# A hybrid attention layer on eight cores: order of the exponentials, of the weight rounding and of the first transfers

### What does this kernel compute?

```python
h = rmsnorm(x, norm_pre_w)
dq, dk, dv, gq, gk, gv, g_lr, mq, gate = split(h @ w_in)          # (1024, 2048) @ (2048, ...)
a = dilated_attention(dq * HEAD_DIM ** -0.5, dk, dv, rel_bias)    # 12 heads, softmax over masked keys
    # logits = q @ k.T + bias;  mx = max(logits);  p = exp(logits - mx);  o = p @ v / sum(p)
o_gla = gla_attention(gq, gk, gv, log_sigmoid(g_lr @ w_gla_gate2 + b) / 16, gla_norm_w)
o_mem = memory_attention(mq, rmsnorm(mem, mem_norm_w), w_mem_kv)
mix = concat(a, o_gla, o_mem)
x = x + rmsnorm((mix * silu(gate)) @ w_out, norm_post_w)
```

### What was edited?

1. In a dilated head the exponential of the 704 keys comes first. The 64 twin columns, which had an exponential of their own ahead of it, are now copied from its result. TensorE waits for the copy only before it turns the second group of blocks. The exponentials of the second head stand at step 7 rather than 5.
2. At the end of `dv0`, `dv1` and `dv2` ScalarE rounds one, one and two units of weights after it has evacuated the first bank of values; before, it rounded one unit ahead of all banks of `dv0` to `dv2`.
3. The gate product of round 7 stands at the first unit of `o2` rather than at the last of `dk5`.
4. The rest of the first columns of x (`xta`, 640 of 768 tokens) is loaded by SyncE's queue, right behind the first weights, and no longer by ScalarE's.
5. After the first unit TensorE makes six more products of ones.

```diff
@@ -138,7 +138,7 @@
     return out + o3[:O3_FIRST] + o0[-1:] + o1[-1:] + o2[-1:] + o3[O3_FIRST:]
 
 
-WARM = 14
+WARM, WARM_BETWEEN = 14, 6
 MIX_ORDER = [b for b in range(N_DIL // 2, KT)] + [b for b in range(N_DIL // 2)]
 ROUNDS = [(0, 4), (4, 4), (8, 2)] + [(10 + p, 1) for p in range(N_DIL // 2)]
 ROUND_OF = [r for r, (_, n) in enumerate(ROUNDS) for _ in range(n)]
@@ -159,7 +159,9 @@
 RAW, PARTS, AHEAD = 8, 5, 4
 
 
-SPLIT_FIRST = {END[name] - 1 for name in WIDTH if name[0:2] in ("dv", "dk") and name != "dk0"}
+SPLIT_FIRST = {END[name] - 1 for name in WIDTH if name[0:2] == "dk" and name != "dk0"}
+HI_IN_EVAC = {"dv0": 1, "dv1": 1, "dv2": 2}
+HI_DONE_EARLY = {u + 1 for u in SPLIT_FIRST} | {END[name] + v for name, n in HI_IN_EVAC.items() for v in range(n)}
 
 
 GATES, DV_ENDS = [f"g{c}" for c in range(4)], [END[f"dv{s}"] for s in range(3)]
@@ -229,7 +231,7 @@
 
 LAST_PAIR = {FIRST["o2"] + 3 * s // 2: s for s in range(KT - 1)}
 
-GATE_AT = {END["g0"] - 1: 0, END["g1"] - 1: 1, **{UNITS.index((f"dk{g}", 0)): g + 1 for g in range(1, 6)}, END["dk5"] - 1: 7, max(LAST_PAIR): 8}
+GATE_AT = {END["g0"] - 1: 0, END["g1"] - 1: 1, **{UNITS.index((f"dk{g}", 0)): g + 1 for g in range(1, 6)}, FIRST["o2"]: 7, max(LAST_PAIR): 8}
 MIX_TURNS = {UNITS.index(("dv2", 5)): 0, UNITS.index(("dv2", 6)): 1, **{UNITS.index((f"dk{g}", 1)): g + 1 for g in range(1, 6)},
              FIRST["o2"] + 1: 7, max(LAST_PAIR) + 2: 8}
 O_COPIES = {("o3", O3_FIRST + 1): "o0", ("o3", O3_FIRST + 2): "o1", ("o3", O3_FIRST + 3): "o2"}
@@ -238,7 +240,7 @@
 
 ATT_IN = {"dv1": ("mem", 0), "dv2": ("mem", 1), **{f"dk{g + 1}": ("dil", g) for g in range(PAIR5)}}
 AT_Q, LOGITS_BY_HALF = 0, (2, 4)
-AT_EXPS = {"mem": (3, 5), "dil": (5, 5)}
+AT_EXPS = {"mem": (3, 5), "dil": (5, 7)}
 AT_LOGITS = (2, 4)
 AT_TURN = {"mem": ((5,), (10,)), "dil": ((6, 8), (10, 12))}
 AT_VALUES = {"mem": (9, 14), "dil": (10, 14)}
@@ -609,6 +611,7 @@
                     src = w_units[PACKED_NO[u], :, :]
                 sp.dma_start(dst, src).then_inc(raw_landed[slot], 16)
                 if u == 0:
+                    sp.dma_start(xta[:, 0, P:TOK_A], x_t[0, :, P:TOK_A]).then_inc(xt_in[0], 16)
                     sp.dma_start(xtb[:, 0, :], x_t[0, :, TOK_A:SEQ]).then_inc(xt_in[0], 16)
                 if u in SPREAD_AT:
                     spread_biases(SPREAD_AT[u])
@@ -810,6 +813,9 @@
                                                   ACT.Copy, scale=inv[:, 2 + b:3 + b] if b < KB - 1 else twin_inv)
                         if i < 2:
                             last.then_inc(v_hi, 1)
+                        if i == 0:
+                            for v in range(HI_IN_EVAC[name]):
+                                hi(END[name] + AHEAD + v)
                 elif kind == "dk":
                     h = KEYS // 2
                     for q in range(2):
@@ -936,10 +942,13 @@
                         src = sc[:, hd, 0:w] if kind == "dil" else ps[:, LB + hd, 0:MEM]
                         if kind == "dil":
 
-                            act.activation(sc[:, hd, KEYS:KB * P], sc[:, hd, KEYS - TWIN:KEYS], ACT.Exp, bias=amax[:, hd:hd + 1], scale=-1.0).then_inc(twin_exp, 1)
-                            act.wait_ge(twin_exp, n - N_MEM + 1)
-                        act.activation(sc[:, hd, 0:w], src, ACT.Exp, bias=amax[:, hd:hd + 1], scale=-1.0,
-                                       accum_out=aden[:, hd:hd + 1]).then_inc(exps, 1)
+                            act.activation(sc[:, hd, 0:w], src, ACT.Exp, bias=amax[:, hd:hd + 1], scale=-1.0,
+                                           accum_out=aden[:, hd:hd + 1]).then_inc(exps, 1)
+                            act.wait_ge(exps, n + 1)
+                            act.activation(sc[:, hd, KEYS:KB * P], sc[:, hd, KEYS - TWIN:KEYS], ACT.Copy).then_inc(twin_exp, 1)
+                        else:
+                            act.activation(sc[:, hd, 0:w], src, ACT.Exp, bias=amax[:, hd:hd + 1], scale=-1.0,
+                                           accum_out=aden[:, hd:hd + 1]).then_inc(exps, 1)
 
             def last_twins():
 
@@ -954,7 +963,6 @@
 
             act.dma_start(cols[:, :], norm_cols).then_inc(cols_in, 16)
             act.dma_start(xta[:, 0, 0:P], x_t[0, :, 0:P]).then_inc(cols_in, 16)
-            act.dma_start(xta[:, 0, P:TOK_A], x_t[0, :, P:TOK_A]).then_inc(xt_in[0], 16)
             act.preload_act_table_set("natural_log_exp_and_others")
             for u in range(AHEAD):
                 hi(u)
@@ -962,7 +970,7 @@
             act.wait_ge(rel_set, 1)
             act.dma_start(rel_sb[0:BUCKETS, :], rel_bias).then_inc(tab_in, 16)
             for u in range(NU):
-                if u - 1 not in SPLIT_FIRST:
+                if u not in HI_DONE_EARLY:
                     hi(u + AHEAD)
                 for j in SQUARES_AT.get(u, ()):
                     squares(j)
@@ -1688,6 +1696,8 @@
                         if k == AT_TURN[kind][hd][t]:
                             m, b0, nb = turns(kind, n, t)
                             pe.wait_ge(exps, n + 1)
+                            if t == 1:
+                                pe.wait_ge(twin_exp, n - N_MEM + 1)
 
                             if m > 0:
                                 pe.wait_ge(p_lo, m)
@@ -1722,9 +1732,13 @@
                 mm.then_inc(m_turned, 1)
 
 
+            def keep_warm(count):
+
+                for _ in range(count):
+                    pe.matmul(ps[:, LR_BANK + 1, 0:P], ones[:, :], ones[:, :], start=True, stop=True)
+
             pe.wait_ge(ones_set, 1)
-            for _ in range(WARM):
-                pe.matmul(ps[:, LR_BANK + 1, 0:P], ones[:, :], ones[:, :], start=True, stop=True)
+            keep_warm(WARM)
             for u in range(NU):
                 name, i = sect(u)
                 if i == 0:
@@ -1754,6 +1768,8 @@
                         gla(h, stage)
                     if att_step(u, k):
                         attention(*att_step(u, k))
+                if u == 0:
+                    keep_warm(WARM_BETWEEN)
                 if u in BIAS_AT:
                     biases(BIAS_AT.index(u))
                 if u == SUMS_AT:
```

### What does the profiler show before the change?

One profiled execution on the slowest core, in us unless ns is written; L12 is line 12 of the kernel. 1 busy time (PEld: TensorE's weight loads), 2 busy tenths in 40 slices (PEclk: granted clock), 3 DMA queues, 4 the chain that ended last, 5 costly groups with the idle time before them and its releaser, 6 DMA issues.

```text
span 657.8 us, 10548 instructions; the slowest of 8 cores (652.5 to 657.8 us)
## 1 busy us (share of the span) xinstructions
PE 632.1 (96%) x3854; PEld 559.5 (85%) x3854; DVE 285.1 (43%) x517; ACT 361.4 (55%) x691; POOL 387.4 (59%) x332
## 2 busy tenths in 40 slices
PE   7999999999989999999999999999989999999884
PEld 6888888888978888888899989999979989899563
DVE  3799635535693222222302312312234344343687
ACT  5788446755863454445544655546483434434664
POOL 1333336637757565556556666577786585685473
PEclk8999999999999999999999999999999999999898
DMA  8988444453555677767776767645666333456672
GB/s 230 278 227 255 121 124 104 148 146 95 145 156 140 181 207 189 211 181 190 211 170 170 207 179 209 182 144 172 196 183 181 114 112 113 136 143 208 204 248 75
DMA packets 65878, 113.18 MB, mean 172 GB/s; under 512 B 12087, under 2 KB 18423, under 8 KB 65828
## 3 DMA queue, kind: packets, MB, share of 16 engines
q1 hardware_dynamic: 62992, 106.62, 57.5%
q0 software_dynamic: 2000, 4.79, 2.7%
q10 hardware_dynamic: 836, 1.11, 0.5%
HBM read 111.39 MB, written 6.99 MB: 180 GB/s over the span
## 4 chain that ended last, share of the span: by engine, by line
PE 82%; DVE 7%; ACT 4%; DMA 3%; issue 2%; POOL 1%; DVEq 0%; ACTq 0%; SPq 0%
PE ps L1566 24%; PE ps L1488 5%; PE ps L1491 5%; PE ps L1494 5%; PE ps L1515 5%; PE ps L1516 4%; PE ps L1517 4%; PE ps L1463 4%; PE ps L1464 4%; PE ps L1462 4%; PE ps L1629 2%; PE ps L1696 1%; PE ps L1705 1%; DMA xta<-in_x_t 1%; PE ps L1670 1%
## 5 line engine op out<-in xcount | busy, mean ns | idle before, releaser
L647 POOL TENSOR_TENSOR w_lo<-w_raw,w_hi 128x512 fp32r<-128x512 f32 x236 | 311.0, 1337 | 193.1 <-ACT w_hi L724 191.3
L724 ACT ACTIVATE w_hi<-w_raw 128x512 fp32r<-128x512 f32 (+1 forms) x314 | 188.0, 622 | 157.1 <-PE ps L1566 38.9
L1566 PE MATMUL ps<-hTa_hi,w_hi 128*128 128x352 f32 (+1 forms) x352 | 93.5, 347 | 5.2 <-ACT hTb_hi L733 3.8
L1566 PE MATMUL ps<-hTa_lo,w_hi 128*128 128x352 f32 (+1 forms) x352 | 88.1, 332 | 0.0
L1051 DVE TENSOR_TENSOR w_lo<-w_raw,w_hi 128x512 fp32r<-128x512 f32 x62 | 54.2, 879 | 77.1 <-ACT w_hi L724 76.8
L1566 PE MATMUL ps<-hTa_hi,w_lo 128*128 128x352 f32 (+1 forms) x320 | 79.9, 331 | 0.0
L1515 PE MATMUL ps<-w_hi,hTa_hi 128*128 128x256 f32 x240 | 68.6, 286 | 0.8 <-POOL w_lo L647 0.7
L1566 PEld LDWEIGHTS ps<-hTa_hi,w_hi 128*128 128x128 f32 x352 | 58.2, 191 | 12.1 <-issue 4.5
L1516 PE MATMUL ps<-w_lo,hTa_hi 128*128 128x256 f32 x240 | 67.2, 280 | 0.0
L1517 PE MATMUL ps<-w_hi,hTa_lo 128*128 128x256 f32 x240 | 67.1, 280 | 0.0
L1566 PEld LDWEIGHTS ps<-hTa_lo,w_hi 128*128 128x128 f32 x352 | 58.4, 190 | 0.0
(11 more groups left out here) (263 smaller groups left out, 1264.5 us busy)
## 6 DMA issues: line engine op xcount, KB each, us to landing
w_raw<-in_w_units SPq DMA_DIRECT2D x274, 256.0 KB, 3.8
w_raw<-in_x_units SPq DMA_DIRECT2D x32, 256.0 KB, 3.5
xta<-in_x_t SPq DMA_DIRECT2D x15, 384.0 KB, 6.1
bias_tables<-bias_rows SPq DMA_DIRECT2D x24, 160.0 KB, 4.2
over_v<-in_w_units SPq DMA_DIRECT2D x14, 256.0 KB, 3.5
w_raw<-in_w_units SPq DMA_DIRECT2D x16, 192.0 KB, 5.6
tab<-bias_tables POOLq DMA_DIRECT2D x12, 256.0 KB, 4.0
xtb<-in_x_t SPq DMA_DIRECT2D x16, 128.0 KB, 6.8
```

What stands on the lines that cost most here:

```text
L647: pool.tensor_tensor(low(u), raw(u), r32(w_hi[:, u % PARTS, :]), ALU.subtract).then_inc(lo_pool, 1)
L724: act.activation(dst[:, 0:n], src[:, 0:n], ACT.Copy).then_inc(hi_done, 1)
L1566: mm = pe.matmul(out_, wt, (thi, tlo)[part], start=first and n == 0 and opens, stop=final and n == len(passes) - 1 and closes)
```

### How fast was the old version?

| | |
|---|---|
| median of 3 runs | 659.6 us (658.66 to 659.74) |
| the profiled execution's own time | 659.58 us |
| its span, slowest core | 657.8 us (cores 652.5 to 657.8) |
| PE busy | 632.1 us, 96% of the span |
| DVE, ACT, POOL busy | 285.1, 361.4, 387.4 us |
| DMA | 113.18 MB, mean 172 GB/s |
| mean granted TensorE clock, 0 to 7 us | 1.00 |
| the same, 610 to 658 us | 0.90 |

### What was expected?

TensorE, busy for 96% of the span, was taken to bound the kernel almost everywhere. The terms 2.5 + 1.2 + 1.0 + 0.6 = 5.3 us came off 659.6; the prediction was 654.4 us, range 651.5 to 658.0.

### What happened to the run time?

Run time went down by 0.7%.

| | before | after |
|---|---|---|
| median | 658.66 us (5 runs) | 653.96 us (5 runs, 652.96 to 654.71) |
| ratio, after to before | | 0.993, 95% interval 0.991 to 0.995 |
| span of the slowest core in the profiled execution | 657.8 us | 652.9 us |
| spans of all cores | 652.5 to 657.8 us | 648.0 to 652.9 us |
| PE busy, slowest core | 632.1 us | 630.0 us |

The kernel is 4.7 us faster; 654.4 us had been forecast.

A forecast was written before the change was run, and what follows sets the result against it.

The forecast's parts named there:

- the start: Kernel start: clock held and transfers reordered, so the first xa unit runs faster and begins earlier; 2.5 us less together.
- the gate product: VectorE, before a low part TensorE awaited 2.0 us: moving the 1.37 us product behind it, with the clock, saves 1.2 us.
- the exponentials: First turns of the dilated heads, waiting 1.5 us in all: without the twin exponential ahead, about 1 us goes.
- six more products of ones fill the gap: After the first unit: 12 instructions, 2.6 us, fill most of the gap, so the clock stays at its upper level.
- this limit: At the start: part of the first xa unit's 2.5 us is given back, the next weights' low part being ready at 16.5 us.
- a clock that stays up behind the wait: Behind the low-part wait tied to the gate product: a clock that stays up may add up to 1 us.
- Rounding between the banks of values: Weights rounded between the banks take up to the 1.4 us wait for GpSimd's low part; 0.6 us counted.

### Why the total was right, and its terms were not

The forecast was 654.4 us and the measured time is 653.96 us, 4.7 us under the kernel before, but three of the four terms were mis-sized, so that the close total is in good part luck: the start and the gate product gave less than forecast, the exponentials more. (The terms added up to 5.3 us off 659.6, which is 654.3; the kernel before came to 658.66 us over five runs.)

**Main cause.** The exponentials carry most of the gain: the large one first with the twin columns copied behind it, together with the second head's two steps later. With that part undone, but for a wait of TensorE for the twin columns that stayed, and all else changed, the kernel took 657.6 us, ratio 0.9980 to the kernel before against 0.993 for the whole change: 3.3 of 4.6 us came back. Done alone on the kernel before it gave 1.9 us (ratio 0.9971, 0.9951 to 0.9991), and its trace 2.5 us in the last 167 us of the program, in the median core. The mechanism is ScalarE's order of work. A pair of heads lost 0.3 us before the first turn of its probabilities, because a 0.35 us twin exponential ran ahead of the 0.89 us one that the turn needs. Putting the large one first, but leaving the second head at its old step, only moved this wait: the second head's exponential then delayed the copy of the first turn by 0.63 us and with it the second turn by 0.30 us, and the kernel took 657.94 us (ratio 0.9991). With the later step but the old order inside a head the ratio was 0.9962 and a pair still took 25.4 us. With both, a pair takes 25.04 rather than 25.41 us.

**Exponentials, forecast 1.0 us: too small.** It counted the waits in front of the first turns (1.5 us in all) as what the new order gives back, and overlooked what the later step does; by itself the new order gave nothing back, as said above. In the kernel before, the second head's exponentials also stood ahead of the rounding of weights in the output projection, and TensorE waited 1.16 us there for GpSimd's low part of those weights. The kernel before, core 1:

```profile
619.18 0.89 ACT L941 ACTIVATE sc<-sc,small 128x704 f32<-128x704 f32 x1
...
620.07 1.14 ACT L724 ACTIVATE w_hi<-over_v 128x512 fp32r<-128x512 f32 x2
...
620.76 1.27 POOL L647 TENSOR_TENSOR vhl<-over_v,w_hi 128x512 fp32r<-128x512 f32 x1 [3.42 <-ACT w_hi L724]
...
622.17 0.47 PE L1488 MATMUL ps<-w_hi,mTb_hi 128*128 128x512 f32 x1 [1.16 <-POOL vhl L647]
```

That wait fell to 0.16 us on the same core. The row was in the list of waits, under the name of GpSimd, and its cause was two steps back, on ScalarE. On cores whose clock stays at 1.00, the stretch of the output projection with the last pair of heads takes 24.0 us before, 23.0 us with the whole change, 23.1 us with only the order inside a head undone, and 24.1 us with only the later step undone.

**Start, forecast 2.5 us: too large.** That the clock stays at its upper level came true on six of the eight cores; on core 6, the slowest before, the granted clock from 12 to 17 us is 1.00 rather than 0.50. The reason given, that six more products of ones fill the gap, was not needed: without them the clock held on six cores as well, since the reordered transfers had shortened the gap to about 1 us. The whole start was worth 1.3 us (in the median core the transposes of the first queries come at 98.7 rather than 100.0 us). The xa unit itself gained what was expected and more: it takes 4.1 us on core 2 now, against 6.3 us on core 6 before, and starts 1.1 us earlier in the median core, not 0.5. But the median start of the second q0 unit, which follows it, went only from 16.8 to 15.2 us, since the low part of its weights (ScalarE's rounding, then VectorE) then sets it: a wait of 0.95 us on the slowest core of the changed kernel, and of 1.4 us on core 1 already in the kernel before. The forecast had named this limit but took too little off for it, and it rested on the worst core, where the clock cost the most; core 1 had a granted clock of 1.00 already. The filling of the gap was also mis-sized: twelve instructions on ones take 1.5 us, not 2.6. Without them, the time was 653.85 us, no loss; with the transfers alone put back it was 654.45 us, and the first queries came at 99.3 us. Either of the two brings at least half of the start's gain.

**Gate product, forecast 1.2 us: wrong step.** This is the elementwise product of round 7, moved from the last unit of `dk5` to the first of `o2`, behind two low parts. The forecast took its 1.37 us on VectorE as work that, moved, would be given back. Most of that was waiting for GpSimd: moved to where GpSimd is idle, the same product of 128x128 takes 0.28 us. What moved up in its place, two low parts of 128x512, was held up in the same way (1.77 us each; 0.68 us where GpSimd is idle). The wait of 1.96 us became one of 0.70 and one of 1.07 us, and the stretch from the queries of the fifth pair of heads to the turn of round 7 gained 0.13 us. With the product put back alone the kernel took 654.92 us (ratio 0.9950, 0.9933 to 0.9966), which is not told apart from 653.96 us. The term also held up to 1 us for a clock that stays up behind the wait. That part stays open: with the product put back the clock fell in the stretch behind it on six of eight cores, with the whole change on four, but it also fell on anything from none to five of eight in other kernels that had the product in its new place.

The Trainium skill, page "SBUF — State Buffer", section "Who interferes with whom", says that a VectorE instruction with two SBUF inputs contends with a GpSimd instruction that reads SBUF, and that the one that issues second blocks. This case's rows agree on the contention: 1.37 against 0.28 us, and 1.77 against 0.68 us, for equal shapes. They also show VectorE as the one that came second: with the product put back, GpSimd's two low parts start at 603.33 us on core 1 and the product of 1.37 us at 603.50.

**Rounding between the banks of values, forecast 0.6 us: about right.** The trace shows 0.7 to 0.8 us less at the end of the last value section (a wait of 1.4 us became 0.4 us), and 0.2 us more before, some 0.5 us net. Undone alone, the time was 653.87 us: the measurement does not resolve half a microsecond.

**What stays open.** The gain of the exponentials is 1.9 us alone and 3.3 us as what is lost without them; the intervals (1.3 and 1.1 us to either side) allow both to be 2.5 us. The mean span of all eight cores, over the timed runs that the ratios rest on, scatters less and leaves the difference standing: 655.1 us before against 653.9 with the exponentials undone (1.2 us left), 655.4 before against 653.5 with them alone (1.9 us gained), 650.4 with the whole change. The traces show two parts of it. The kernel with the exponentials undone kept TensorE's wait for the twin columns, and took 0.7 us longer than the kernel before from the first pair of heads to the end. And in the kernel with the exponentials alone the clock fell on six of eight cores in the output projection, at up to 1.5 us a core (three of eight before). Whether the parts of the change also help each other, no run tells.

### What carries over to other kernels?

A wait that one engine causes may be two engines back: before moving work on ScalarE, list all that stands behind it in its queue, here the copy of a turn and the rounding of the next weights, and ask of each how soon TensorE needs it. Taking a small operation from in front of a critical one is worth nothing if the next large one then stands ahead of the following step; move both. And an elementwise operation that takes far longer than its shape does elsewhere in the same trace (1.37 against 0.28 us) is waiting: moving it moves the wait to its successor.

### What did the runs show of the hardware?

VectorE can lose against several GpSimd instructions in a row. On core 2 of the changed kernel a subtraction of 128x352, which takes 1.30 us at this place on the other seven cores and 0.51 us at best, took 4.46 us. VectorE's and GpSimd's timelines there:

```profile
603.83 4.46 DVE L1195 TENSOR_TENSOR kT_lo<-kTn,kT_hi 128x352 fp32r<-128x352 f32 x1 [0.19 <-ACT kT_hi L823]
...
602.50 1.71 POOL L669 TENSOR_TENSOR tab<-tab,pad 128x704 f32<-128x704 f32 x1
604.18 1.28 POOL L650 TENSOR_TENSOR vhl<-over_v,w_hi 128x512 fp32r<-128x512 f32 x1
605.43 2.48 POOL L650 TENSOR_TENSOR w_lo<-w_raw,w_hi 128x512 fp32r<-128x512 f32 x2
...
608.83 0.47 PE L1496 MATMUL ps<-w_hi,mTa_hi 128*128 128x512 f32 x1 [3.41 <-DVE kT_lo L1197]
```

It started at 603.83 us and ended only when GpSimd's run of four instructions had, at 607.9 us; the same happened on core 7 of the kernel before (4.63 us, and a wait of TensorE of 3.6 us). On other cores GpSimd paused for 0.55 us between two of them, and VectorE got through.

The clock of TensorE also fell on some cores after the waits at the start of the output projection, and each full fall cost 1.5 us from the turn of round 7 to that of round 8: such a core of the changed kernel took 24.5 us at a mean granted clock of 0.93, its products of 512 columns being at 0.63 us or so for a while, where one at 1.00 took 23.0 us. In one profiled execution each, the clock fell there on three of eight cores of the kernel before and on four of the changed one; on six with the gate product alone put back, and on six with the exponentials alone changed; on two, one and none with the products of ones, the transfers or the rounding alone undone; and on three, five and two in the kernels that undid the exponentials, only their later step, or only their order. So the place of the gate product alone does not decide it, and what does stays open. Since the time is that of the slowest of eight cores, such a fall on one core is enough to show in it; it is one reason why most stretches repeat to 0.05 us while times spread by 2 us.
